# Residual sums in PSUM, squares on GpSimd, memory norm one job later, forget rows loaded in pairs

## The diff under test

The sum of the memory's squares over partitions is issued after the third WO job, not the second, and what follows it moves with it. The reciprocal root of the first block's norm stays in PSUM (`S[0]`). The residual tiles are formed in the four PSUM banks `T` and `O` in turn; ScalarE copies each to `y`, and GpSimd sums the squares behind its weight splits. The eight loads of forget rows are issued two at a time in attention steps 1, 2, 5 and 6. `add_square` is the helper at L2007.

```diff
@@ -645,7 +645,7 @@
 
             for c in range(4):
                 tiles_job(0, 2, JB["WO"] + c, 2, GB["WO"] + 2 * c, merged, k_ready=("merged_ready", 0) if c == 0 else None)
-                if c == 1:
+                if c == 2:
                     pe.wait_ge(s_("accm_done"), KT)
                     norm_sum(S[1], rstd_m[:], CTX).then_inc(s_("summ_done"), 1)
 
@@ -1071,10 +1071,10 @@
                     for k in range(KT):
                         W(act, "accm_done", k)
                         f(sqm, mem[:, k], ACT.Square).then_inc(s_("sqm_ready"), 1)
-                if m == 4:
+                if m == 6:
                     act.wait_ge(s_("summ_done"), 1)
                     f(rstd_m, S[1][:, 0:CTX], ACT.Sqrt, scale=1.0 / D, bias=eps).then_inc(s_("rmsm_ready"), 1)
-                if m == 6:
+                if m == 7:
                     for k in range(KT):
                         act.wait_ge(s_("hmf_ready"), k + 1)
                         f(hm[0][:, k], mem[:, k], ACT.Copy).then_inc(s_("hm_hi"), 1)
@@ -1092,10 +1092,12 @@
 
 
             def x1_tile(k):
+                x1 = (T + O)[k % 4]
                 act.wait_ge(s_("x1_ready"), k + 1)
-                f(h2[0][:, k], y[:, k], ACT.Copy, scale=par[:, P_MIX + k:P_MIX + k + 1]).then_inc(s_("h2_hi"), 1)
+                f(h2[0][:, k], x1[:], ACT.Copy, scale=par[:, P_MIX + k:P_MIX + k + 1]).then_inc(s_("h2_hi"), 1)
                 W(act, "acc1_done", k)
-                f(sq, y[:, k], ACT.Square).then_inc(s_("sq1_ready"), 1)
+                f(sq, x1[:], ACT.Square).then_inc(s_("sq1_ready"), 1)
+                f(y[:, k], x1[:], ACT.Copy).then_inc(s_("sq1_ready"), 1)
                 if k < 6:
                     act.dma_start(xin[k % 2], A["x_natural"][:, k + 2]).then_inc(s_(f"xin{k % 2}"), 16)
 
@@ -1110,11 +1112,12 @@
                     hi_of("mkv_hi", 0, 2, g, dst, acc[g % 2][:, 0:256])
                 if c == 0:
                     act.wait_ge(s_("sum_done"), 1)
-                    f(rstd, S[0][:], ACT.Sqrt, scale=1.0 / D, bias=eps).then_inc(s_("rms_ready"), 1)
+                    f(S[0][:], S[0][:], ACT.Sqrt, scale=1.0 / D, bias=eps).then_inc(s_("rms_ready"), 1)
                 if c == 4:
                     wait_evacuated(act, 0, 2, GB["MKV"] + 7)
                     act.dma_start(mkv_dram[:, 0:16 * 256], mkv_all[:, 0:16 * 256]).then_inc(s_("mkv_spilled"), 16)
                 if c == 5:
+                    act.wait_ge(s_("sq1_ready"), 2 * KT)
                     act.dma_start(x_dram, y).then_inc(s_("x_spilled"), 16)
                 if c == 6:
                     act.wait_ge(s_("sum_done"), 2)
@@ -1158,15 +1161,16 @@
                     f(sel16, fl_sel, ACT.Copy).then_inc(s_("sel_ready"), 1)
                     for dst in (cum16, ncum16):
                         f(dst.rearrange("p (a n) -> p a n", n=128), fl_sel[:, 0:4], ACT.Copy, scale=0.0).then_inc(s_("sel_ready"), 1)
-                    act.wait_ge(s_("cum_lo"), 2)
-                    act.wait_ge(s_("sel_ready"), 3)
-                    for r in (0, 64):
-                        for n, dst in ((0, cum16), (2, ncum16)):
-                            act.dma_start(dst[r:r + 8].bitcast(f32), cumst[n][0:8].bitcast(f32)).then_inc(s_("cum_in"), 16)
-                            act.dma_start(dst[r + 8:r + 16].bitcast(f32), cumst[n + 1][0:8].bitcast(f32)).then_inc(s_("cum_in"), 16)
-
-
-            act.wait_ge(s_("cum_in"), 128)
+
+
+            def load_cum(i):
+                r, n = 64 * (i // 2), 2 * (i % 2)
+                for half_rows in range(2):
+                    dst = (cum16, ncum16)[i % 2][r + 8 * half_rows:r + 8 * half_rows + 8]
+                    act.dma_start(dst.bitcast(f32), cumst[n + half_rows][0:8].bitcast(f32)).then_inc(s_("cum_in"), 16)
+
+            act.wait_ge(s_("cum_lo"), 2)
+            act.wait_ge(s_("sel_ready"), 3)
             act.wait_ge(s_("x_spilled"), 16)
 
             def load_strip2(n):
@@ -1214,6 +1218,8 @@
                 if j == 0 and n < PAIRS - 1:
                     act.wait_ge(s_("acc_ready"), GB["DQK"] + 2 * n + 2)
                     split_hi(act, 0, 2, JB["DQK"] + n + 2)
+                if m in (1, 2, 5, 6):
+                    load_cum((1, 2, 5, 6).index(m))
                 if j == 0 and n in (1, 2):
                     act.wait_ge(s_("max_done"), after(m - 1))
                     load_strip2(n + 1)
@@ -1605,12 +1611,11 @@
 
             for c in range(4):
                 split_job(v, 0, 2, JB["WO"] + c + 1)
-                if c == 2:
+                if c == 3:
                     v.wait_ge(s_("rmsm_ready"), 1)
                     link(nc.vector.reciprocal(rstd_m, rstd_m))
                     for k in range(KT):
                         stt(mem[:, k], mem[:, k], vec(P_MKV + k), rstd_m, MUL, MUL).then_inc(s_("hmf_ready"), 1)
-                if c == 3:
                     for k in range(KT):
                         v.wait_ge(s_("hm_hi"), k + 1)
                         lo(hm[1][:, k], mem[:, k], hm[0][:, k]).then_inc(s_("hm_ready"), 1)
@@ -1619,19 +1624,15 @@
 
             def x1_tile(k):
                 if k < KT:
-                    link(tt(y[:, k], y[:, k], rstd, MUL))
+                    x1 = (T + O)[k % 4]
+                    W(v, "sq1_ready", 2 * (k - 3))
+                    link(tt(x1[:], y[:, k], S[0][:], MUL))
                     v.wait_ge(s_(f"xin{k % 2}"), 16 * (k // 2 + 1))
-                    tt(y[:, k], y[:, k], xin[k % 2], ADD).then_inc(s_("x1_ready"), 1)
+                    tt(x1[:], x1[:], xin[k % 2], ADD).then_inc(s_("x1_ready"), 1)
                 if k > 0:
                     k -= 1
-                    v.wait_ge(s_("h2_hi"), k + 1)
-                    stt(h2[1][:, k], y[:, k], vec(P_MIX + k), h2[0][:, k].bitcast(f32), MUL, SUB).then_inc(s_("h2_ready"), 1)
-                    v.wait_ge(s_("sq1_ready"), k + 1)
-                    if k == 0:
-                        nc.vector.tensor_copy(acc_sq, sq).then_inc(s_("acc1_done"), 1)
-                    else:
-                        v.wait_ge(s_("acc1_done"), k)
-                        tt(acc_sq, acc_sq, sq, ADD).then_inc(s_("acc1_done"), 1)
+                    v.wait_ge(s_("sq1_ready"), 2 * k + 2)
+                    stt(h2[1][:, k], (T + O)[k % 4][:], vec(P_MIX + k), h2[0][:, k].bitcast(f32), MUL, SUB).then_inc(s_("h2_ready"), 1)
 
             for c in range(8):
                 if c == 0 or c > 4:
@@ -1644,7 +1645,7 @@
                         tuple(p[:, t, 256 * (c - 4):256 * (c - 4) + 256] for p in mv)
                     free_acc(lo(d[1], acc[g % 2][:, 0:256], d[0]), g)
                 if c == 0:
-                    reciprocal_of(1, rstd)
+                    reciprocal_of(1, S[0][:])
                 if 1 <= c < 5:
                     x1_tile(2 * c - 2)
                     x1_tile(2 * c - 1)
@@ -2022,6 +2023,9 @@
                 gp.wait_ge(s_("acc_ready"), GB["MKV"] + 2 * c)
                 gp.wait_ge(s_("lo_done"), JB["MKV"] + c + 1)
                 split_job(gp, 0, 2, JB["MKV"] + c + 1)
+                for k in (2 * c - 2, 2 * c - 1):
+                    gp.wait_ge(s_("sq1_ready"), 2 * k + 1)
+                    add_square("acc1_done", k, acc_sq, sq)
 
 
             gp.wait_ge(s_("lo_done"), JB["DQK"] + 2)
```

## The program it belongs to

```python
# end of the first block: y is merged @ w_o
x = x + gt * rmsnorm(y, post_g)
# second block: hybrid attention on rmsnorm(x), forget attention among it
proj = rmsnorm_2(x, g_mix) @ w_in_2
log_f = jax.nn.log_sigmoid(fl + b_forget)
cum = jnp.cumsum(log_f, axis=1).transpose(0, 2, 1)
sb = einsum('bhqd,bhkd->bhqk', q, k) * scale + (c_q[..., None] - cum[:, :, None, :])
...
# later, cross attention on a memory of 256 tokens
k, v = jnp.split(rmsnorm_2(mem, g_mem_kv) @ w_kv, 2, axis=-1)
```

## Where the time went without the edit

| what | value |
|---|---|
| median of 3 runs | 1850.8 us (1849.66 to 1852.88) |
| the profiled execution, its span | 1851.19 us, 1849.5 us |
| busy PE, DVE, ACT, POOL | 95%, 47%, 38%, 18% |
| mean granted TensorE clock | 0.974 |
| PE busy of 15 us, 800 to 815 us; clock | 10.37 us; 0.89 |
| PE busy of 20 us, 850 to 870 us; clock | 12.80 us; 0.90 |
| PE busy of 20 us, 870 to 890 us; clock | 15.84 us; 0.76 |
| PE busy of 27 us, 930 to 957 us; clock | 20.47 us; 0.95 |
| memory norm on VectorE: reciprocal L1610, gains L1612, differences | 1.74, 4.29, 2.76 us |
| last weight split of WO on VectorE (L240) | 828.97 to 831.26 us |
| eight forget-row issues on ScalarE's queue (L1165, L1166) | 947.4 to 952.9 us |

### One profiled run, no edit

The page is one execution under the profiler, slowest core; times in us unless marked ns, Lnnn a source line. Parts: engine busy times, 40 slices in busy tenths (PEclk is TensorE's granted clock), DMA queues, the critical chain, the costliest instruction groups (busy, mean ns, idle before and its releaser), DMA issues.

```text
span 1849.5 us, 24538 instructions
## 1 busy us (share of the span) xinstructions
PE 1756.9 (95%) x9020; PEld 1433.5 (78%) x9020; DVE 870.6 (47%) x1460; ACT 693.6 (38%) x1184; POOL 327.5 (18%) x253
## 2 busy tenths in 40 slices
PE   6799999999999999987889998999999999999996
PEld 2797888778888888877887777777787788888884
DVE  4524555634445333337635566434455463535353
ACT  3324555633333222264445654332345421212121
POOL 0106666533330000034003421000100200000002
PEclk9899999999999999998999997999999999999998
DMA  8221212123333322224732110222521223222221
GB/s 297 78 77 52 79 50 68 46 97 113 116 122 125 111 94 91 91 91 151 282 101 75 56 43 24 69 98 96 217 69 62 72 91 114 91 91 91 91 92 46
DMA packets 37664, 181.30 MB, mean 98 GB/s; under 512 B 3432, under 2 KB 14056, under 8 KB 19408
## 3 DMA queue, kind: packets, MB, share of 16 engines
q1 hardware_dynamic: 29304, 150.12, 23.9%
q10 hardware_dynamic: 8280, 30.09, 4.7%
HBM read 169.57 MB, written 10.50 MB: 97 GB/s over the span
## 4 chain that ended last, share of the span: by engine, by line
PE 85%; DVE 5%; ACT 3%; issue 2%; DMA 2%; POOL 1%; ACTq 1%; DVEq 0%; SPq 0%; POOLq 0%
PE acc L334 23%; PE acc L335 22%; PE acc L336 22%; PE O L467 2%; PE acc L368 2%; PE acc L370 2%; PE acc L369 2%; PE O L388 2%; PE S L455 1%; PE T L591 1%; PE O L466 1%; ACT wh L234 1%; PE S L494 1%; DVE wl L240 1%; DVE rarena L1383 1%
## 5 line engine op out<-in xcount | busy, mean ns | idle before, releaser
L334 PE MATMUL acc<-rarena,wh 128*128 128x512 f32 (+1 forms) x1928 | 762.4, 395 | 13.8 <-DVE rarena L1383 5.3
L335 PE MATMUL acc<-rarena,wh 128*128 128x512 f32 (+1 forms) x1928 | 751.5, 390 | 0.0
L336 PE MATMUL acc<-rarena,wl 128*128 128x512 f32 (+1 forms) x1928 | 751.0, 390 | 0.0
L334 PEld LDWEIGHTS acc<-rarena,wh 128*128 128x128 f32 x1928 | 367.2, 190 | 100.9 <-issue 13.3
L336 PEld LDWEIGHTS acc<-rarena,wl 128*128 128x128 f32 x1928 | 365.4, 190 | 82.9
L335 PEld LDWEIGHTS acc<-rarena,wh 128*128 128x128 f32 x1928 | 365.7, 190 | 77.6 <-issue 0.5
L240 DVE TENSOR_TENSOR wl<-raw,wh 128x2048 fp32r<-128x2048 f32 x110 | 252.9, 2299 | 290.9 <-ACT wh L234 290.9
L234 ACT ACTIVATE wh<-raw 128x2048 fp32r<-128x2048 f32 x129 | 246.2, 1908 | 194.5 <-PE acc L336 172.2
L2009 POOL COPY farena<-farena 128x512 f32<-128x512 f32 (+1 forms) x5 | 4.9, 977 | 846.1 <-ACT farena L1368 318.7
L368 PE MATMUL acc<-wh,rarena 128*128 128x256 f32 x384 | 112.8, 294 | 24.6 <-DVE rarena L1383 17.3
L240 POOL TENSOR_TENSOR wl<-raw,wh 128x2048 fp32r<-128x2048 f32 x19 | 88.1, 4637 | 202.8 <-ACT wh L234 202.8
(11 more groups left out here) (243 smaller groups left out, 1808.5 us busy)
## 6 DMA issues: line engine op xcount, KB each, us to landing
raw<-in_w SPq DMA_DIRECT2D x129, 1024.0 KB, 5.0
early<-in_wmod SPq DMA_DIRECT2D x8, 1024.0 KB, 12.4
farena<-in_gate ACTq DMA_DIRECT2D x4, 1024.0 KB, 5.0
mkv_scratch<-rarena ACTq DMA_DIRECT2D x2, 2048.0 KB, 10.5
rarena<-mkv_scratch ACTq DMA_DIRECT2D x1, 4096.0 KB, 19.3
farena<-in_rpb ACTq DMA_DIRECT2D x16, 240.0 KB, 3.7
farena<-in_x_grid SPq DMA_DIRECT2D x2, 1024.0 KB, 8.4
o_scratch<-farena ACTq DMA_DIRECT2D x8, 256.0 KB, 5.5
```

Of the source, the lines that this page charges most:

```text
L334: mm(o, w[0], m[0], start=start, stop=False)
L335: mm(o, w[0], m[1], start=False, stop=False)
L336: return mm(o, w[1], m[0], start=False, stop=stop)
```

## Timing with the edit

Run time stayed within half a per cent, down by 0.24%.

| | kernel before | changed kernel |
|---|---|---|
| median, 13 runs each | 1851.07 us (1845.76 to 1855.35) | 1846.11 us (1844.51 to 1849.28) |
| profiled execution's span | 1849.5 us | 1843.1 us |
| mean granted TensorE clock | 0.974 | 0.978 |

The ratio is 0.9976, with a 95% interval of 0.9967 to 0.9985: the changed kernel is faster by 4.4 us, and by 2.8 to 6.1 us within the interval. The forecast was 9 us. The time lies inside the forecast range of 1834 to 1848 us, but the step is only about half as large.

A forecast was written before the change was run, and what follows sets the result against it. TensorE was taken to bound the kernel, except for a few waits between the first block's output projection and the second block's attention. Terms 4 - 6 - 7.5 + 0.5 = -9 us gave 1842 us, range 1834 to 1848.

The forecast's parts named there:

- the memory norm: First block's output projection: summing one job later wins nothing, VectorE's chain ends near 840 against 836 us; +4 us.
- the residual: Residual sums in PSUM: three VectorE stalls of about 4.3 us go, GpSimd gains two additions before each later split; -6 us.
- the loads of forget rows: Eight ScalarE transfer issues, 5.5 us, behind a 7.1 us wait: in pairs they hide behind attention-step projections; -7.5 us.
- +0.5 us given back: Attention steps: cost of the forget-row issues spread there in pairs of 1.3 us; +0.5 us.
- a cycle of 8.3 us: GpSimd's weight splits: 4.9 us plus two additions and a hand-over, about 8.3 us where it was 11.
- additions that hold the jobs back: GpSimd's additions keep key/value jobs at the 11 us cycle; with spread issues delaying exponentials in full, 1855 us; slower 0.05.
- The crowded transfers: Transfers at 890 us, which part of the residual's shorter GpSimd cycle would meet; no size of their own.

## Afterwards

### Why the prediction was half right

The forecast was 9 us faster, as +4 us for the memory norm, -6 us for the residual, -7.5 us for the loads of forget rows and +0.5 us given back by them. Measured was 4.4 us faster. The direction holds, and so does the part of the loads. The residual part failed in its path: what GpSimd's additions wait for was left out. The memory norm was right in its path and put too small.

**What the gain is.** The loads of forget rows are the main cause of the gain; the residual adds 3.5 us, and the later memory norm takes 5.4 to 6.7 us back. Before, ScalarE issued eight small transfers in a row, from 947.4 to 952.9 us, while TensorE waited 7.1 us for the result of a values job to be evacuated. With only those issues spread in pairs over attention steps, the kernel took 1844.24 us, ratio 0.9965, 6.5 us faster; the wait fell to 1.4 us. The forecast was 7 us net (-7.5 + 0.5).

**The memory norm: right mechanism, term too small.** The prediction said that moving the sum one job later wins nothing, because the next job waits for ScalarE's evacuation in any case, and that the normed memory would come 4 us late. In the trace of the changed kernel the third job did wait 5.7 us for that evacuation. From the sixth output-projection tile's evacuation to the first key/value job it took 15.2 us (824.54 to 839.70) where it had been 11.0 us (824.86 to 835.86), 4.2 us more. Left out was what the new wait does to the clock: TensorE idled 3.56 us, and its first key/value job then ran 7.3 us instead of about 5.5 us, with 256-column matmuls 0.21 us apart instead of 0.11. With the norm alone put back into the changed kernel the ratio was 0.9947 instead of 0.9976, so the term was 5.4 us, give or take 3; moved alone in the kernel before it cost 6.7 us, give or take 2. The Trainium skill ("TensorE: Matmul & The Clock Gate", "What's actually happening") has two levels of TensorE's clock, 1.2 GHz when idle and 2.4 GHz when busy. The trace agrees: the spacing after the wait is about twice that without one.

With only TensorE's sum of squares put back behind the second job, and the steps after it left late, the ratio stayed at 0.9976. So the price lies in the late use: VectorE's weight split comes first, then 1.75 us of reciprocal, 4.31 us of gains and 2.76 us of differences. The sum itself, which the prediction gave 1.08 us behind the third job, took TensorE 0.25 us there until the next matmul started.

**The residual: the step that failed.** The prediction said that GpSimd's additions, 1.3 us each, ahead of its splits of 4.9 us would make a cycle of 8.3 us in place of 11 us, and gave the part -6 us. With the residual part alone the kernel took 1847.84 us, ratio 0.9981: 3.5 us. The stalls did go: no residual instruction of VectorE took over 0.75 us, where one had taken 4.98 us. But the splits started 10.0, 7.7 and 12.2 us apart. The 11 us were misread too: in the kernel before they started 6.1, 9.6 and 11.3 us apart, so with the additions the last one began later, and not earlier. The sum of GpSimd's own work left out whom the additions wait for. The square comes from ScalarE, which first has to see TensorE's job end, evacuate it, and make the next high part. So one split began at 874.75 us though its input was ready at 870.24. TensorE waited 5.87 us for that split, and its slow clock comes on top: 0.83 from 850 to 890 us. Apart from the 7.1 us, TensorE's waits for VectorE and GpSimd at the two lines of the weight jobs came to 14.2 us in the kernel before and to 12.8 us here: most of them only changed their name. The rest of the 3.5 us is not traced to a place. The prediction had named additions that hold the jobs back as a sign of being wrong, but put nothing for it into the sum.

With the additions behind the splits and a second buffer for the square, the same part took 1837.55 us, ratio 0.9935. That is 8.5 us better than with the additions ahead, give or take 3, and 12.0 us better than the kernel before. The order and the second buffer were not timed apart, but ahead of the split at 874.75 us it was GpSimd that waited, 4.42 us for ScalarE's square, and ScalarE waited for no buffer. The splits started 5.9, 6.9 and 7.3 us apart, the waits came to 6.9 us in place of 12.8, and the granted clock from 845 to 930 us was 1.00 in place of 0.92. The crowded transfers, which the prediction named as a limit, did not make the shortfall: they were busy 0.89 of the time from 870 to 890 us, and TensorE 18.76 of 20 us at full clock. They come next, though: ScalarE then waited 3.57 and 2.09 us for weights, and TensorE 1.4 us for a low part made behind them.

The stalls themselves agree with the Trainium skill. "SBUF — State Buffer", "Who interferes with whom", says that a VectorE instruction with two SBUF inputs contends with a GpSimd instruction that reads SBUF, and that one with at most one SBUF input, outside its two-port modes, does not. The additions of two SBUF tiles took 4.98 us beside a split of GpSimd; those with a PSUM operand took 0.70 us inside one. (The 0.43 us that the prediction set beside the 4.98 us belong to a tile of half the size.)

**The sum.** The parts alone measured +6.7, -3.5 and -6.5 us, together -3.3 us, against -4.4 us for all three. Each is uncertain by 1.7 to 2.5 us, so the gap of 1.1 us says nothing: as far as these times can tell, the parts add up. No run joined the early norm, the additions behind the splits and the moved loads.

### What to carry to other kernels

When an engine with spare time is given more work, ask whom the new instruction waits for, and put it behind whatever a bottleneck engine waits for: here the same additions took 8.5 us more ahead of the weight splits with one buffer than behind them with two. A wait taken from TensorE pays only if nothing else holds its next job, and moving a producer later moves its whole chain of consumers. Price a new wait on TensorE with the slow matmuls behind it: 3.6 us of waiting, with 1.8 us of slow clock in the next job, cost 5.4 us. A run of small transfer issues on an engine that also evacuates PSUM is worth splitting up, since undoing 5.5 us in one piece gained 6.5 us, though pairs of about 1.3 us brought 1.7 us of other waits.

### What was not expected of the hardware

The number of slow matmuls after nearly the same idle time differs from one trace to the next, in kernels that do the same work up to that place. With the residual part alone, TensorE waited 4.37 us, did the small sum of the memory's squares and waited 0.42 us; then came four matmuls of 0.63 us behind the first. With the residual part and GpSimd's additions behind its splits, which changes nothing before that place, there were ten. In the changed kernel with only TensorE's sum put back there were twelve. Timeline of TensorE with the residual part alone:

```profile
812.06 0.77 PE L334 MATMUL acc<-rarena,wh 128*128 128x512 f32 x1 [0.42 <-ACT farena L1088]
812.62 0.63 PE L335 MATMUL acc<-rarena,wh 128*128 128x512 f32 x1
```

The same stretch of the changed kernel with only the sum put back is still slow 4.8 us after its restart at 813.12 us:

```profile
817.95 0.63 PE L336 MATMUL acc<-rarena,wl 128*128 128x512 f32 x1
```

A slow matmul starts 0.43 us before the next, a fast one 0.23 us, so eight more of them make 1.6 us. A difference of 1 to 2 us between two single traces at such a place need not be an effect of the change.

The contention of VectorE and GpSimd also works the other way. In the changed kernel a weight split on VectorE, with two SBUF inputs, took 2.79 us instead of 2.29, and the GpSimd addition that fell into it took 2.57 us instead of 1.28:

```profile
883.20 2.79 DVE L240 TENSOR_TENSOR wl<-raw,wh 128x2048 fp32r<-128x2048 f32 x1
...
884.54 2.57 POOL L2013 TENSOR_TENSOR farena<-farena 128x512 f32<-128x512 f32 x1 [0.71 <-ACT farena L1099]
```
